# Modulation vectors as VectorE dots and GpSimd products around the delta projection

### What is the reference?

```python
def rmsnorm(x, g):
    return x * lax.rsqrt(jnp.mean(x * x, axis=-1, keepdims=True) + 1e-6) * g

def adaln_params(cvec, w, b):                  # six vectors: shift, scale, gate, twice
    m = jax.nn.silu(cvec) @ w + b
    return [mi[..., None, :] for mi in jnp.split(m, 6, axis=-1)]

def modulate(x, g, shift, scale):
    return rmsnorm(x, g) * (1 + scale) + shift

def gdn_project(h, w_in, conv_w, a_log, dt_bias):
    p = h @ w_in                               # 1024 -> 4 * 1024 + 32
    qkv = jax.nn.silu(centred_depthwise_conv(p[..., :3072], conv_w))   # 5 taps
    z, a, bt = p[..., 3072:4096], ...          # a, bt: 16 columns each
    g = -exp(a_log) * softplus(a + dt_bias)
    beta = sigmoid(bt)
    q = l2norm(heads(q)) * 128 ** -0.5         # 8 heads of 128
    k = l2norm(heads(k))
    return q, k, v, z, g, beta
...
# then: the gated delta rule over the heads, the output projection, a mixture of
# 16384 experts with product keys, windowed attention, a second mixture,
# and a second block (mLSTM, sparse attention, a gated feed-forward layer)
```

### What was edited?

At the start, the first 1024 modulation values stay on TensorE (eight `ada` tiles), and the next 1024 come as eight transposed `adas` tiles, of which VectorE takes two dots each against the rows of silu(c); those rows are now loaded at the start, kept in the space of `zT`, and written to HBM for the later stage. Two of the waits for all engines become waits for each. In the projection the `adat` tiles stand two places earlier. Condition 0 of each tile is a product on GpSimd (into `cond_`), whose sum ScalarE takes; condition 1 is the same, in place in the slot, for even tiles, and a VectorE dot for odd ones. The inverse norms are split into two fp32r parts on partitions 0 to 7 and 32 to 39, spread by one fp32r product, a step later than before. Small products for the final weights move behind the projection.

```diff
@@ -28,7 +28,7 @@
 
 HYBRID_FIRST = (12, 13, 8, 9, 10, 11, 14, 15, 0, 1, 2, 3)
 
-ADA_BEHIND = range(4, 28)
+ADA_BEHIND = range(2, 26)
 
 
 class Signal:
@@ -204,9 +204,9 @@
         src = d["ada"][256 * q:256 * q + 256, 512 * n:512 * n + 512]
         out.append((("ada", n, q), src.rearrange("(c p) n -> p c n", p=128), 1024, True))
 
-    for n in range(4):
-        for q in range(4):
-            ada(n, q)
+    for k in range(8):
+        ada(k // 4, k % 4)
+        out.append((("adas", k), d["adas"][k], 1024, True))
     out.append((("gdn_ab",), d["gdn_ab"].rearrange("(c p) n -> p c n", p=128), 256, True))
     for n in range(32):
         add("gdn_in", 32, order=[n])
@@ -276,10 +276,10 @@
             self.made[name] = self.nc.alloc_sbuf_tensor_at(name, list(shape), F32, offset=self.top)
         return self.made[name]
 
-    def over(self, name, shape, first):
+    def over(self, name, shape, first, dt=F32):
 
         if name not in self.made:
-            self.made[name] = self.nc.alloc_sbuf_tensor_at(name, list(shape), F32, offset=self.offset[first])
+            self.made[name] = self.nc.alloc_sbuf_tensor_at(name, list(shape), dt, offset=self.offset[first])
         return self.made[name]
 
...
@@ -427,7 +423,8 @@
             j = before[i]
             if j is not None:
                 if j in release:
-                    sp.wait_ge(*release[j])
+                    for signal, event in release[j]:
+                        sp.wait_ge(signal, event)
                 elif whole(j):
                     sp.wait_ge(s_used, j)
                 else:
...
@@ -677,35 +667,78 @@
     final_w = alloc(ctx, "final_w", [128, 8, 2])
     final_g = alloc(ctx, "final_g", [128, 8])
 
-    def start():
+    def start(row, junk):
+
+        s_first, s_table = S("start_dot"), [S(f"crow_loaded{j}") for j in range(2)]
+        dots = alloc(ctx, "start_dots", [128, 16])
+        first = alloc(ctx, "silu_first", [128, 1])
+        for j in range(2):
+            act.dma(row[j], d["crow"][:, j, :]).then_inc(s_table[j], 0, 16)
+        act.dma(XT[:, :, :], d["xT"]).then_inc(s_x, 0, 16)
 
         dve.set(cond[:, :, :], 0.0).then_inc(s_cond, "zero")
+        act.act(first[:, :], eps[:, 0:1], ACT.Silu)
+        act.wait_ge(s_small, 0)
         act.wait_ge(s_cond, "zero")
         act.act(cond[:, :, 0:2], sm("cT").rearrange("p (c j) -> p c j", j=2), ACT.Silu).then_inc(s_cond, 0)
+        for j in range(2):
+            act.wait_ge(s_table[j], 0)
+            act.act(row[j], row[j], ACT.Silu).then_inc(s_cond, ("row", j))
+        root_table()
+        act.wait_ge(s_cst, 0)
+
+        pe.wait_ge(s_small, 0)
+        pe.wait_ge(s_eps, 3)
         pe.wait_ge(s_cond, 0)
-        for t in range(16):
+        sums = {3: (0, 1), 4: (2, 3), 5: (4, 5), 6: (6, 7)}
+        for t in range(8):
             ada_pe(t // 4, t % 4, 2 + t // 4)
-            if t >= 8:
-                norm_sum("g1", t - 8, 0, 512, 7)
-            if t >= 5 and t % 4 == 1:
-                ada_turn(t // 4 - 1, 6, 8 * (t // 4 - 1))
-        ada_turn(3, 6, 24)
+            if t == 3:
+                pe.wait_ge(s_cst, 0)
+            for c in sums.get(t, ()):
+                norm_sum("g1", c, 0, 512, 7)
+            if t == 5:
+                ada_turn(0, 6, 0)
         norm_spread("g1", 512)
-        root_table()
+        ada_turn(1, 6, 8)
         for c in range(8):
             norm_square("g1", c, 0, 512, lambda c: act.wait_ge(s_x, 0))
-            if c in (1, 3, 5):
-                ada_evict(c // 2, 2 + c // 2)
+            if c == 3:
+                ada_evict(0, 2)
         norm_root("g1", 0, 512, 7)
-        ada_evict(3, 5)
+        ada_evict(1, 3)
         hi_to(at[("gdn_in", 0)])
-        dve.wait_ge(s_x, 0)
-        norm_inverse("g1", 512)
-        dve.wait_ge(s_col, 3)
-        ada_bias(0, 16, 6, "first")
+
+        dve.wait_ge(s_small, 0)
+        for k in range(8):
+            i = at[("adas", k)]
+            dve.wait_ge(arrived[slot(i)], i)
+            for j in range(2):
+                dve.wait_ge(s_cond, ("row", j))
+                if k:
+                    dve.wait_ge(s_first, (k - 1, j))
+                dve.dot(junk[j], slots[slot(i)], row[j], dots[:, 2 * k + j:2 * k + j + 1]).then_inc(s_first, (k, j))
+            release[i] = [(s_first, (k, 1))]
+            if k == 6:
+                norm_inverse("g1", 512)
+        dve.wait_ge(s_first, (7, 1))
+        dve.tt(mod[:, 0, 8:16, :], dots[:, :].rearrange("p (n j) -> p n j", j=2),
+               bc(sm("adab0")[:, 8:16].unsqueeze(2), (128, 8, 2)), ADD).then_inc(s_mod, "first")
+        dve.wait_ge(s_col, 1)
+        dve.tt(mod[:, 0, 0:8, :], bank[6][:, 0:16].rearrange("p (n j) -> p n j", j=2),
+               bc(sm("adab0")[:, 0:8].unsqueeze(2), (128, 8, 2)), ADD).then_inc(s_mod, "shift")
         ada_scale(0, 0, "first")
+        act.wait_ge(s_mod, "shift")
...
@@ -713,26 +746,24 @@
     def mods(l, q, j):
 
         return gsc[:, l, q, :, j], mod[:, l, 24 * q:24 * q + 8, j], mod[:, l, 24 * q + 16:24 * q + 24, j]
-
-    start()
-
-
 
     def gdn():
         with ExitStack() as st:
             qT, kT, vT = (alloc(st, n, [128, 8, 512]) for n in ("g_q", "g_k", "g_v"))
             zT = alloc(st, "g_z", [128, 8, 512])
+            crow = [zT[:, 4 + 2 * j:6 + 2 * j, :].rearrange("p a b -> p (a b)") for j in range(2)]
+            start(crow, [qT[:, j, :].bitcast(BF16) for j in range(2)])
 
             decay = [alloc(st, "g_g", [128, 4, 16])]
             decay += [n_xn[2][:, 64 * k:64 * k + 64].rearrange("p (a b) -> p a b", a=4) for k in range(8)]
             gc = alloc(st, "g_c", [128, NGDNC])
             act.dma(gc[:, :], d["gdnc"]).then_inc(S("gdn_constants"), 0, 16)
-            gdn_project(qT, kT, vT, zT, decay, gc)
+            gdn_project(qT, kT, vT, zT, decay, gc, crow)
             mem.free_top()
             gdn_heads(qT, kT, vT, decay, gc)
             gdn_out(vT, zT)
 
-    def gdn_project(qT, kT, vT, zT, decay, gc):
+    def gdn_project(qT, kT, vT, zT, decay, gc, row):
 
         s_conv, s_silu, s_wab = S("gdn_conv"), S("gdn_silu"), S("gdn_wab_hi")
...
@@ -745,15 +776,18 @@
             acc = [alloc(st, f"g_acc{i}", [128, 2, 256]) for i in range(2)]
             sq = [alloc(st, f"g_sq{i}", [128, 512]) for i in range(2)]
             inv = [alloc(st, f"g_inv{i}", [128, 512]) for i in range(2)]
+            pick = alloc(st, "g_pick", [128, 8], F32R)
             abT = inv[0]
             ab = alloc(st, "g_ab", [128, 4, 32])
             wab = pair(st, "g_wab", [128, 8, 32])
             tx = [alloc(st, f"g_t{i}", [128, 4, 16]) for i in range(3)]
             ea = alloc(st, "g_ea", [128, 16])
             dots = alloc(st, "g_dots", [128, 48])
-            row = (n_sq2[:, :], n_xn3[:, 0:1024])
-            rest = [cond_[:, 512 * j:512 * j + 512].bitcast(BF16) for j in range(2)]
-            s_row2, s_rows, s_dot = S("cond_rows_loaded"), S("cond_rows"), S("ada_dot")
+            both_inv = mem.over("g_both", [128, 1024], "n_sq", F32R)
+            split_inv = [both_inv[:, 512 * k:512 * k + 512] for k in range(2)]
+            junk = n_rs[:, :].bitcast(BF16)
+            s_part, s_sum2, s_dot = S("ada_product"), S("ada_product_sum"), S("ada_dot")
+            s_pick, s_ihi = S("gdn_pick"), S("gdn_inverse_hi")
             w_in = [at[("gdn_in", n)] for n in range(32)]
             i_ab = at[("gdn_ab",)]
...
@@ -779,11 +813,11 @@
 
                 def spread(j):
                     if j % 8 == 0:
-                        pe.wait_ge(s_inv, ("inverse", j // 8))
+                        pe.wait_ge(s_inv, ("lo", j // 8))
                     if j >= 2:
                         pe.wait_ge(s_inv, j - 2)
                     k = j % 8
-                    pe.mm(bank[6 + j % 2][:, :], bc(ident[0:8, k:k + 1], (8, 128)), inv[j // 8][0:8, :], True,
+                    pe.mm(bank[6 + j % 2][:, :], bc(pick[0:40, k:k + 1], (40, 128)), split_inv[j // 8][0:40, :], True,
                           True).then_inc(s_norm, ("spread", j))
 
                 for n in proj_pe(w_in, h, 0, 512, lambda n: bank[n % 4], free, normed("g1"), 3):
@@ -814,9 +848,9 @@
                     if n == ROOT[0]:
                         pe.wait_ge(s_gate, "Gl")
                     for k in range(2):
-                        if n - ROOT[k] - 1 in range(4):
-                            spread(8 * k + 2 * (n - ROOT[k] - 1))
-                            spread(8 * k + 2 * (n - ROOT[k] - 1) + 1)
+                        if n - ROOT[k] - 2 in range(4):
+                            spread(8 * k + 2 * (n - ROOT[k] - 2))
+                            spread(8 * k + 2 * (n - ROOT[k] - 2) + 1)
 
             def scalar():
...
@@ -837,11 +871,33 @@
                     scale, bias = ((128.0, eps[:, 1:2]), (1.0, eps[:, 0:1]))[k]
                     act.act(inv[k][0:8, :], bank[4 + k][0:8, :], ACT.Sqrt, bias=bias[0:8], scale=scale).then_inc(s_sq, ("root", k))
 
+                def high(k):
+                    act.wait_ge(s_inv, ("inverse", k))
```

(122 more changed lines are left out.)

### Where does the old version spend its time?

The page is one execution under the profiler, slowest core; times in us unless marked ns, Lnnn a source line. Parts: engine busy times, 40 slices in busy tenths (PEclk is TensorE's granted clock), DMA queues, the critical chain, the costliest instruction groups (busy, mean ns, idle before and its releaser), DMA issues.

```text
span 3680.1 us, 59883 instructions
## 1 busy us (share of the span) xinstructions
PE 3436.9 (93%) x24101; PEld 3198.8 (87%) x24101; DVE 2779.3 (76%) x4946; ACT 1600.1 (43%) x2472; POOL 1472.6 (40%) x796
## 2 busy tenths in 40 slices
PE   7997999899988999899999999999998999988899
PEld 5656999878988999889999986999998999877799
DVE  3886777648999998688888867788764777757575
ACT  2323444433334555333333336456663333457453
POOL 1334555333777777655555400586672000000000
PEclk8998999999999999999999999999999999998999
DMA  5333112423776999989999730577777888631365
GB/s 186 115 114 115 47 47 81 132 75 93 242 227 220 338 333 334 342 300 339 336 335 342 290 99 14 162 238 228 257 247 265 273 276 277 215 117 57 101 192 161
DMA packets 250819, 751.20 MB, mean 204 GB/s; under 512 B 24112, under 2 KB 101808, under 8 KB 243248
## 3 DMA queue, kind: packets, MB, share of 16 engines
q1 hardware_dynamic: 124288, 431.28, 36.4%
q10 hardware_dynamic: 89392, 181.86, 13.9%
q0 software_dynamic: 36864, 134.23, 9.6%
HBM read 661.82 MB, written 84.93 MB: 203 GB/s over the span
## 4 chain that ended last, share of the span: by engine, by line
PE 62%; DVE 18%; DMA 10%; ACT 5%; issue 3%; POOL 1%; ACTq 0%; SPq 0%; DVEq 0%
PE ps L139 60%; DMA paGg<-paG 4%; DVE paone L81 3%; DVE n_sq L114 2%; DMA ring<-in_v 2%; DVE lo L81 2%; PE ps L142 2%; ACT hi L134 2%; DMA parow<-in_u_rows,paidx 2%; DVE paR L81 2%; POOL lo L81 1%; DVE g_b L81 1%; DMA ring<-in_gdn_in 1%; ACT L130 1%; DVE g_acc L93 1%
## 5 line engine op out<-in xcount | busy, mean ns | idle before, releaser
L81 POOL TENSOR_TENSOR lo<-ring,hi 128x1024 fp32r<-128x1024 f32 x392 | 967.5, 2474 | 1046.2 <-ACT hi L134 1044.6
L134 ACT ACTIVATE hi<-ring 128x1024 fp32r<-128x1024 f32 x725 | 768.5, 1061 | 916.9 <-PE ps L139 630.3
L81 DVE TENSOR_TENSOR lo<-ring,hi 128x1024 fp32r<-128x1024 f32 (+1 forms) x333 | 406.1, 1221 | 238.1 <-ACT hi L134 237.7
L139 PE MATMUL ps<-pahh,hi 128*128 128x384 f32 (+1 forms) x1152 | 408.4, 355 | 25.3 <-POOL lo L81 22.4
L139 PE MATMUL ps<-pahl,hi 128*128 128x384 f32 (+1 forms) x1152 | 397.6, 345 | 0.0
L139 PE MATMUL ps<-pahh,lo 128*128 128x384 f32 (+1 forms) x1152 | 397.4, 345 | 0.0
L139 PE MATMUL ps<-pchh,hi 128*128 128x256 f32 x1152 | 332.8, 289 | 11.4 <-POOL lo L81 9.7
L139 PE MATMUL ps<-pchh,lo 128*128 128x256 f32 x1152 | 325.3, 282 | 0.0
L139 PE MATMUL ps<-pchl,hi 128*128 128x256 f32 x1152 | 325.0, 282 | 0.0
L139 PEld LDWEIGHTS ps<-pahh,hi 128*128 128x128 f32 x1152 | 220.8, 192 | 33.0 <-POOL lo L81 25.2
L139 PE MATMUL ps<-g_b,g_b 128*128 128x128 f32 x1856 | 233.0, 278 | 12.7 <-ACT g_b L134 9.3
(11 more groups left out here) (477 smaller groups left out, 9726.5 us busy)
## 6 DMA issues: line engine op xcount, KB each, us to landing
ring<-in_u SPq DMA_DIRECT2D x256, 512.0 KB, 4.3
ring<-in_v SPq DMA_DIRECT2D x256, 512.0 KB, 4.8
ring<-in_adat SPq DMA_DIRECT2D x80, 512.0 KB, 3.6
paA<-paga ACTq DMA_DIRECT2D x128, 192.0 KB, 4.6
paG<-paR ACTq DMA_DIRECT2D x12, 2048.0 KB, 8.7
paAg<-paA ACTq DMA_DIRECT2D x16, 1536.0 KB, 7.9
paGg<-paG ACTq DMA_DIRECT2D x16, 1536.0 KB, 22.4
ring<-in_ffn_up SPq DMA_DIRECT2D x44, 512.0 KB, 3.8
```

What stands on the lines that cost most here:

```text
L81: return Op(self.e.tensor_tensor(out, a, b, op) if self.real else None)
L134: return Op(self.e.activation(out, a, ACT.Copy, scale=scale) if self.real else None)
L139: return Op(self.e.matmul(out, l, r, start=start, stop=stop, skip_group_check=skip) if self.real else None)
```

### How long did it take before?

| | |
|---|---|
| time, median of 3 runs | 3687.96 us (3682.81 to 3691.54) |
| the profiled execution | 3681.4 us, its span 3680.1 us |
| PE busy | 3436.9 us, 93% |
| DVE busy | 2779.3 us, 76% |
| ACT busy | 1600.1 us, 43% |
| POOL busy | 1472.6 us, 40% |
| first matmul of the delta projection | at 63.45 us |
| last step of VectorE's dots there | `mod` at 300.58 us |

### What did the forecast say?

The projection stage was taken to wait on its ring of load slots, not one busy engine: 3688 us, less 15 at the start, plus 110 for the stage, gives 3783 us, between 3735 and 3815.

### Faster or slower?

Run time went up by 2.2%.

The changed kernel takes 3763.69 us (median of 4 runs, 3762.0 to 3769.33) against 3685.39 us for the kernel before in the same comparison. The ratio is 1.0224, with a 95% interval of 1.019 to 1.0257: slower by 78 us. The profiled execution has a span of 3762.1 us.

A forecast was written before the change was run, and what follows sets the result against it.

The forecast's parts named there:

- The ring closed in each step: Projection stage: release, load, hi, lo, product, release in a row; 11.4 us to odd tiles, 15.0 to even, mean 13.2.
- The terms: Parts of a projection step: load 5.3 us, hi to lo 1.14, lo 2.5, product 2.5, sum 1.1.
- The last tiles: End of the projection stage: about 20 us after the 22 steps of 13.2 us.
- The start: Before the projection: eight ada tiles leave TensorE 21 us of work, then the load limits; 15 us gained.
- The end of the stage: Projection stage, taken as 63.45 to 300.58 us before: from 237 us to 347 us, or +110.
- The way to the other side: Projection loads run ahead of hi: steps 6.3 us, stage about 217 us, kernel about 3650 us; chance of faster 0.12.
- The lighter VectorE and the spread: Projection stage: lighter VectorE work and shorter spread lie beside the ring and give nothing back.

### Why was the prediction right?

The prediction gave 3783 us, 3735 to 3815, and the changed kernel takes 3764 us, 78 us more than before. The main cause is that in the projection stage of the delta block each load waits for a slot that is freed only behind work on the load before it: a step costs load, split and product in a row, 12.95 us in the mean, where the same work issued two steps earlier takes 8.68.

**The ring closed in each step: right, and the main cause.** In that stage one queue loads weight tiles (gdn_in, split by ScalarE into `hi` and by GpSimd into `lo`) and modulation tiles (adat) in turn into six slots, and the change gives GpSimd products and ScalarE sums of each adat tile. The prediction held that GpSimd's products would stand between `lo` and the release of an adat slot, so that release, load, `hi`, `lo`, product and release run one behind the other. With the same products, dots and sums only issued two steps earlier, the kernel took 3667.5 us against 3763.7 us, 96 us less, on the same amount of work. In the changed kernel ScalarE's `hi` starts 4.8 us after each release, and GpSimd is idle 6 to 7 us ahead of each `lo`; in the earlier order `hi` follows the sum within 0.1 us and GpSimd is idle 2.2 us. With both dots back on VectorE and all else as changed the kernel took 3671.6 us. With the second product and sum of every other tile made a VectorE dot it took 3724.1 us, and the steps were 2.0 us shorter in the mean.

**The terms: most a little too large.** The load was put at 5.3 us; in the kernel before it is 5.6 us from the release to `hi` and 5.2 from the issue of the gdn_in load, and in the kernel after 4.8 from the release. `lo` was put at 2.5 and is 2.35; a product at 2.5 and is 2.4; a sum at 1.1 and is 1.2; hi to lo 1.14 and is 1.13. So the steps are 10.6 and 14.3 us where 11.4 and 15.0 were forecast. Some steps are longer, as where a square root with its table load and a reciprocal come in, one of them 19.7 us; the mean of twenty steps is 12.95 us where 13.2 was forecast. That it comes so near is partly luck: undisturbed steps have a mean of 12.5, and the forecast had no term for the disturbed ones, which add 0.5. The Trainium skill, DMA: Bandwidth & Descriptors, section "Anatomy of one DMA — SWDGE (gpsimd) path", gives a transfer issued by GpSimd 2.0 us plus its bytes at 436 GB/s and says that a semaphore is waited for on the issuing sequencer before dispatch. An estimate by its figures for the two loads of 512 KB behind each release, taken as one transfer, is 4.4 us. The loads here are issued by SP, so the figure is not one for their path; the trace has 4.8 us from the release to `hi`. The trace agrees on the wait: the queue sends nothing until the release at 191.39 us, and the load goes out at 191.41.

**The last tiles: the term that was off most.** The stage was put at 347 us up to its last modulation values and took 331.3: 41 us up to the first release, 259 for twenty steps, 31 for the rest. The forecast had 37 us, then 264 for the same twenty steps, and 46 for the rest (two more steps of 13.2 and 20 us). Once the last adat tile is loaded no adat load stands ahead of the gdn_in loads, and the last steps take less than a full round: some of the last gdn_in tiles were there when `hi` came to them. That is 15 us too much at the end and 5 in the steps, against 4 too little at the head, or 16 of the 19 us between forecast and result; another 2.6 are the kernel before, taken at 3688 us and measured at 3685.4 in the comparison.

**The start: right in size, and it varies.** Put at 15 us, it is 14.05 us in the profile (first projection matmul at 49.40 instead of 63.45 us). The three other kernels with the same start have it at 49.98, 52.43 and 57.12 us, so a gain of 6 to 14 us is what the profiles show. The reason given for the size was that eight tiles leave TensorE 21 us of work and the load then sets the pace. The traces bear that out only in part: in the kernel after the DMA engines are fully busy from 10 to 30 us and at 0.78 from 30 to 40, and TensorE is busy for all of 20 to 40 us in each of the four traces. The clock granted to it there is 0.95 and 0.92 where the projection starts at 49.40 and 49.98, and 0.79 and 0.87 where it starts at 52.43 and 57.12 (in the last it is 0.50 from 40 to 45 us, with TensorE busy throughout).

**The end of the stage: right by the way of a wrong mark.** The prediction took the last step of VectorE's dots (300.58 us before) as the stage's end. TensorE's last tiles ended it: the first copy of the next stage came at 323.25 us before and at 402.75 after. Here both marks moved alike, 80.1 and 79.5 us. They need not: with the products and sums issued earlier `mod` comes 12 us sooner in the stage than before (225.3 instead of 237.1 us from the first matmul), but the stage to the first copy is 258.25 us against 259.8, a gain of 1.6 us. What that kernel wins over the one before (3667.5 against 3685.6 us) is thus mostly the start, 13.5 us in its profile. Why three different arrangements of the dots end at 258 to 260 us was not traced.

**The way to the other side: the condition was the right one, and its price was too low.** It was said that steps of 6.3 us and 3650 us would come if the loads ran ahead. With the products and sums issued two steps earlier they do, and the steps are 8.7 us in the mean: the forecast counted GpSimd alone, but ScalarE's sum and `hi` and GpSimd's `lo` and products still follow one another. The sum of `lo` 2.35, one and a half products 3.6, a sum 1.25 and `hi` 1.06 is 8.3, and disturbed steps add the rest. The whole kernel took 3667 us.

**The lighter VectorE and the spread gave nothing in the stage, as forecast.** VectorE was busy 203.9 of 238 us before and 149.6 of 332 us after. With the new spread and the dots on VectorE the stage took 258.1 us, as before (259.8). TensorE's busy time in it fell from 237.0 to 227.5 us, so the 9.5 us less work bought next to no time. What the spread does alone was not tried.

### What carries over to other kernels?

When work moves to another engine in a ring of buffers, follow the release of the buffer and not the busy share: GpSimd was busy 152 of 332 us in this stage, and yet its 2.4 us product cost its whole length in every step. If what frees a slot stands behind what the next load feeds, on the same engine, each step costs load, split and product in a row. Issuing the freeing work as soon as its tile is there, two steps earlier here, took off 96 us with the same instructions. It made good the loss, and no more: the stage came out 1.6 us shorter than in the kernel before, where all dots are on VectorE, so moving them won next to nothing there.

### What did the runs show of the hardware?

GpSimd and VectorE hold each other up where both read two tensors from SBUF. Timeline of the kernel before, two dots and a `lo`:

```profile
190.54 1.22 DVE L114 CUSTOM_DVE_ANT_0 cond<-ring,n_sq 128x1024 bf16<-128x1024 f32 x1
...
190.88 3.11 POOL L81 TENSOR_TENSOR lo<-ring,hi 128x1024 fp32r<-128x1024 f32 x1 [4.57 <-ACT hi L134]
...
191.68 3.38 DVE L114 CUSTOM_DVE_ANT_0 cond<-ring,n_xn 128x1024 bf16<-128x1024 f32 x1
```

A VectorE dot of 128x1024 takes 1.22 us by itself, and so does the first one here, which begins ahead of the `lo`. The `lo` ends 2.2 us after that dot's end, and the second dot, 3.38 us long, ends 1.1 us after the end of the `lo`: each does its own work once the one that began ahead of it is done. The Trainium skill, SBUF — State Buffer, section "SBUF: two separate sides", says that of a GpSimd operation that reads SBUF and a VectorE operation with two inputs there, the one that starts first gets the pair of ports for its whole instruction and that the other one blocks fully. The dots agree with it: 1.22 us and a `lo` of about 2.3 make at most 3.5, and 3.4 is the longest dot in this stage.

A VectorE reciprocal, which has one input, holds GpSimd up too. Timeline of the kernel after, in its longest step of 19.7 us:

```profile
289.69 3.33 DVE L102 RECIPROCAL g_inv<-g_inv 8x512 f32<-8x512 f32 x1
...
290.11 6.22 POOL L81 TENSOR_TENSOR ring<-ring,g_z 128x1024 f32<-128x1024 f32 x1
...
292.95 1.15 DVE L114 CUSTOM_DVE_ANT_0 n_rs<-ring,g_z 128x1024 bf16<-128x1024 f32 x1
```

The product of 2.4 us takes 6.22: it ends 2.2 us after the end of the dot behind the reciprocal. In the kernel before a `lo` begun at 170.58 us beside a reciprocal (169.13, 3.34 us) takes 5.17 us and also ends 2.2 us after the end of the dot behind it (172.40, 1.15 us). The other way round nothing is held up: in the kernel after a product begun at 187.81 us takes 2.39 us, and the reciprocal begun at 187.89 its 3.34. Why a reciprocal does this no run here shows. All this is a side effect: the average GpSimd `lo` is 2.36 us in the slow kernel and 2.86 with both dots back on VectorE, where the kernel is 92 us faster.

TensorE's granted clock fell along with its idle time: from the first projection matmul to the first copy of the next stage it was 0.94 before and 0.83 after, and 0.93 with both dots back on VectorE. That last kernel gives TensorE the same instructions in the stage as the kernel after (883 matmuls in either trace); it was busy 227.5 of 258.1 us there and 251.3 of 353.35 in the kernel after. So the slower clock adds about 24 us to its busy time. It is not in the chain that makes the loss: none of release, load, `hi`, `lo`, product and sum runs on TensorE.
